# First modulation of a two-block transformer: weight blocks as the stationary operand, condition columns moving

**Profile.** The page is one execution under the profiler, slowest core; times in us unless marked ns, Lnnn a source line. Parts: engine busy times, 40 slices in busy tenths (PEclk is TensorE's granted clock), DMA queues, the critical chain, the costliest instruction groups (busy, mean ns, idle before and its releaser), DMA issues.

```text
span 3096.1 us, 45987 instructions
## 1 busy us (share of the span) xinstructions
PE 3007.1 (97%) x18914; PEld 2692.5 (87%) x18914; DVE 2103.8 (68%) x2247; ACT 970.9 (31%) x1027; POOL 703.4 (23%) x614
## 2 busy tenths in 40 slices
PE   8999999999999999999998899999999999999999
PEld 5778889988887888878888699899989999999999
DVE  5864359767279533795637766687797868768764
ACT  2112232212131121221215333343544334354443
POOL 1220100124114010130201022231462313227110
PEclk9999999999999999999999999999999999999999
DMA  7543235322245332453623387586647868755564
GB/s 265 190 150 95 95 94 193 137 97 81 100 131 196 117 95 95 131 196 109 207 96 123 123 261 242 183 273 218 204 158 249 257 201 276 239 180 196 160 189 150
DMA packets 501666, 522.74 MB, mean 169 GB/s; under 512 B 15733, under 2 KB 433831, under 8 KB 501479
## 3 DMA queue, kind: packets, MB, share of 16 engines
q1 hardware_dynamic: 498536, 513.76, 50.2%
q0 software_dynamic: 2944, 6.32, 1.0%
HBM read 518.97 MB, written 1.05 MB: 168 GB/s over the span
## 4 chain that ended last, share of the span: by engine, by line
PE 78%; DVE 15%; ACT 3%; issue 3%; DMA 1%; POOL 0%; SPq 0%; DVEq 0%; ACTq 0%
PE ps L2292 23%; PE ps L2378 15%; PE ps L2468 13%; PE ps L2320 8%; PE ps L2492 7%; DVE wl L1278 4%; DVE acc L1232 3%; PE ps L2357 2%; DVE lnp L1232 2%; ACT wh L850 2%; PE ps L2336 2%; PE ps L2405 1%; DVE mraw L1239 1%; PE ps L2738 1%; PE ps L2770 1%
## 5 line engine op out<-in xcount | busy, mean ns | idle before, releaser
L1278 DVE TENSOR_TENSOR wl<-wraw,wh 128x2048 fp32r<-128x2048 f32 x341 | 825.4, 2421 | 516.1 <-ACT wh L850 511.5
L850 ACT ACTIVATE wh<-wraw 128x2048 fp32r<-128x2048 f32 x341 | 652.5, 1914 | 905.4 <-PE ps L2378 378.8
L2292 PE MATMUL ps<-xh,wh 128*128 128x512 f32 (+1 forms) x1504 | 554.7, 369 | 15.2 <-DVE wl L1278 14.9
L2292 PE MATMUL ps<-xh,wl 128*128 128x512 f32 (+1 forms) x1504 | 550.3, 366 | 0.0
L2292 PE MATMUL ps<-xl,wh 128*128 128x512 f32 (+1 forms) x1504 | 550.1, 366 | 0.0
L2468 PE MATMUL ps<-xh,wh 128*128 128x258 f32 x1408 | 405.1, 288 | 11.3 <-DVE wl L1278 7.7
L690 POOL CAST hh<-ht 128x256 f32 (+1 forms) x176 | 143.7, 817 | 1172.3 <-DVE ht L1668 848.1
L2468 PE MATMUL ps<-xh,wl 128*128 128x258 f32 x1408 | 400.6, 285 | 0.0
L2468 PE MATMUL ps<-xl,wh 128*128 128x258 f32 x1408 | 399.7, 284 | 0.0
L1232 DVE SCALAR_TENSOR_TENSOR acc<-mraw,svec,acc 128x1024 f32<-128x1024 f32 x259 | 347.6, 1362 | 6.1 <-DVE prea L1317 0.4
L2292 PEld LDWEIGHTS ps<-xh,wh 128*128 128x128 f32 x1504 | 285.4, 190 | 62.8 <-DVE wl L1278 17.0
(11 more groups left out here) (443 smaller groups left out, 5465.1 us busy)
## 6 DMA issues: line engine op xcount, KB each, us to landing
wraw<-in_ffn_w_in SPq DMA_DIRECT2D x352, 512.0 KB, 4.7
wraw<-in_ffn_w_out SPq DMA_DIRECT2D x176, 512.0 KB, 4.2
mraw<-in_ada_w SPq DMA_DIRECT2D x72, 1024.0 KB, 6.0
mraw<-in_w_mod SPq DMA_DIRECT2D x64, 1024.0 KB, 6.1
wraw<-in_gmlp_w_in SPq DMA_DIRECT2D x48, 512.0 KB, 4.2
wraw<-in_mix_w_in SPq DMA_DIRECT2D x48, 512.0 KB, 4.5
wraw<-in_gmlp_w_out SPq DMA_DIRECT2D x24, 512.0 KB, 3.9
first_w<-in_w_mod SPq DMA_DIRECT2D x8, 1024.0 KB, 10.9
```

Of the source, the lines that this page charges most:

```text
L850: act.activation(wh[:, slot], wraw[:, slot], ACT.Copy).then_inc(whi_done, 1)
L1278: dve.tensor_tensor(wl[:, slot], wraw[:, slot], wh[:, slot].bitcast(F32), ALU.subtract)\
L2292: m = pe.matmul(ps[:, bank, 0:width], a, b, start=k == p == 0, stop=k == KD - 1 and p == 2)
```

**Starting point.**

| what | value |
|---|---|
| median of 3 runs | 3098.36 us |
| the profiled execution's own time | 3097.77 us |
| its span in the trace | 3096.1 us |
| TensorE busy | 3007.1 us, 97% |
| VectorE busy | 2103.8 us, 68% |
| share of TensorE in the chain that ended last | 78% |
| first product of the first modulation | starts at 7.91 us |
| transposes of `x` in that chain | start at 39.18 us, take 1.90 us |
| factor `prea` computed | starts at 41.90 us |
| transfers from 8 to 44 us | 367 to 422 GB/s in every 4 us |

**Computes.**

```python
def modulation(cond, w_mod, b_mod):
    m = jax.nn.silu(cond) @ w_mod + b_mod      # (1024) @ (1024 x 9216)
    return jnp.split(m[..., None, :], N_MOD, axis=-1)

def modulate(x, shift, scale):
    return x * (1.0 + scale) + shift

m_lat = modulation(c, w_mod[i], b_mod[i])
m_ctx = modulation(c_ctx, w_mod[i], b_mod[i])
x_lat = ffn_sublayer(x_lat, m_lat[0], m_lat[1], m_lat[2], ...)
x_ctx = ffn_sublayer(x_ctx, m_ctx[0], m_ctx[1], m_ctx[2], ...)
```

**Patch.** Each load's sixteen 128x128 blocks become the stationary operand, and the two condition columns move over them, so the sums come out as columns, 16 to a section in one PSUM bank. The bias is brought into the same columns first, by eight products of the bias rows with a 2x2 identity, the first of which clears the bank. VectorE's addition of the bias rows, the turning of rows to columns and their semaphores go. The transposes of `x` move from behind the eighth load's products to in front of them.

```diff
--- before.py
+++ after.py
@@ -326,7 +326,7 @@
         mraw_full = [sem("mraw_full0"), sem("mraw_full1")]
         mod_used = sem("mod_used")
         first_full = [sem("first_full%d" % i) for i in range(6)]
-        first_used, first_bias, first_rows = sem("first_used"), sem("first_bias"), sem("first_rows")
+        first_used, first_bias = sem("first_used"), sem("first_bias")
         bias_full, bias_used = sem("bias_full"), sem("bias_used")
         cols_ready, mcol_done = sem("cols_ready"), sem("mcol_done")
         fold_ready = sem("fold_ready")
@@ -1578,10 +1578,7 @@
                         dve.tensor_copy(wst[:, 4 * half:4 * half + 4].rearrange("p a b -> p (a b)"), ps[:, half])\
                             .then_inc(wst_ready, 1)
                 dve.wait_ge(first_used, 4 * (sec + 1))
-                dve.wait_ge(first_bias, 16)
-                dve.tensor_tensor(gate[0:nc_, sec], ps[0:nc_, 4 + 2 * sec:6 + 2 * sec].rearrange("p a b -> p (a b)"),
-                                  gate[0:nc_, sec], ALU.add).then_inc(first_rows, 1)
-                dve.wait_ge(cols_ready, sec + 1)
+                dve.sem_inc(cols_ready, 1)
                 dve.tensor_copy(modc[:, 0, sec, 0:nc_], ps[:, 4 + 2 * sec, 0:nc_ * KD].rearrange("p (k c) -> p c k", c=nc_))\
                     .then_inc(mcol_done, 1)
                 if sec == 0:
@@ -2400,11 +2397,20 @@
             for n in range(8):
                 sec, q = divmod(n, 4)
                 pe.wait_ge(first_full[n % 6], 16 * (n // 6 + 1))
-                for half in range(2):
-                    for jj in range(2):
-                        m = pe.matmul(ps[0:nc_, 4 + 2 * sec + half], svec[:, cs, 2 * q + jj],
-                                      first_w[:, n % 6, jj, half * 512:(half + 1) * 512],
-                                      start=q == jj == 0, stop=q == 3 and jj == 1)
+                if n == 7:
+                    pe.wait_ge(wst_ready, 2)
+                    pe.wait_ge(x_full, 16)
+                    transposes(subs[0], 0)
+                if q == 0:
+                    pe.wait_ge(first_bias, 16)
+                    for kc in range(KD):
+                        pe.matmul(ps[:, 4 + 2 * sec, nc_ * kc:nc_ * (kc + 1)], gate[0:nc_, sec, kc * P:(kc + 1) * P],
+                                  ident[0:nc_, 0:nc_], start=kc == 0, stop=False, skip_group_check=True)
+                for jj in range(2):
+                    for kc in range(KD):
+                        m = pe.matmul(ps[:, 4 + 2 * sec, nc_ * kc:nc_ * (kc + 1)],
+                                      first_w[:, n % 6, jj, kc * P:(kc + 1) * P], svec[:, cs, 2 * q + jj],
+                                      start=False, stop=q == 3 and jj == 1, skip_group_check=True)
                 m.then_inc(first_used, 1)
                 if n == 2:
                     pe.wait_ge(ws_full, 16)
@@ -2413,17 +2419,6 @@
                                          ht[:, g // 4, (g % 4) * P:(g % 4 + 1) * P], ident[:])
                         if g % 4 == 3:
                             m.then_inc(wst_ps, 1)
-                if n == 7:
-                    pe.wait_ge(wst_ready, 2)
-                    pe.wait_ge(x_full, 16)
-                    transposes(subs[0], 0)
-                if n in (4, 7):
-                    pe.wait_ge(first_rows, 1 + n // 7)
-                    for kc in range(KD):
-                        m = pe.transpose(ps[:, 4 + 2 * (n // 7), nc_ * kc:nc_ * (kc + 1)], gate[0:nc_, (n // 7), kc * P:(kc + 1) * P],
-                                         ident[0:nc_, 0:nc_])
-                    m.then_inc(cols_ready, 1)
-
             pe.wait_ge(mcol_done, 2)
             pe.wait_ge(x_full, 32)
             transposes(subs[0], 1)
```

**Effect.** The edit cost 1.0% of the run time.

The changed kernel takes 3127.89 us (median of 4 runs, 3126.77 to 3136.34) against 3097.6 us (4 runs) of the kernel before on the same chip: ratio 1.0103, 95% interval 1.009 to 1.0116. That is slower by about 30 us. One of the four runs lies 8 us above the other three, and no trace of it is kept. The profiled execution spans 3125.0 us, 28.9 us more than before.

What follows compares the result with a forecast made beforehand. TensorE was taken to bound the start; at the low clock, 60.5 us for 30.8, doubled transposes and some 3 us behind them made 36 us later, 3134. Predicted 3132 us, range 3096 to 3138.

Steps and rivals of the forecast that it cites:

- TensorE bounds the start: Until the first modulated input, TensorE runs without a gap from 7.91 us; every microsecond there moves the end one for one.
- The price of a record, by the nearest row: Block products: 0.105 us a record from one-column products, 26.9 us for 256 records; 0.21 us each at the low clock.
- The clock stays low under two-column products: First modulation: likelier than not the clock stays at 1.2 GHz, so 288 records take 60.5 us instead of 30.8.
- the transposes may raise the clock for part of the stretch: Transposes between the two-column products may raise the clock for part of the stretch; the time would then lie between.
- What follows the stretch: Behind the stretch, the context's transposes and the first feed-forward products start at the low clock, some 3 us.
- The transposes within the stretch: The two sets of transposes inside the stretch, 1.0 and 1.9 us, double at the low clock.
- At the full clock: The stretch to the first modulated input takes 32.3 us against 30.8, about 1.5 us later, 3100 us.
- The other side that was named: Block records take perhaps 0.06 us, weights' arrival near 29 us bounds, 3089 us; chance of over 0.2% faster 0.10.

**Why the prediction was right.**

**The main cause.** The change makes the kernel slower because its two-column products leave TensorE's clock at 1.2 GHz for nearly the whole of the first modulation. The 256 block records and 32 bias records take 58.5 us; the products and turnings that they replace took 30.8 us. With the two condition columns repeated to 128, moving over the same blocks, the clock rose at 17.5 us, the factor that everything waits for came at 48.4 us instead of 72.1, and the kernel took 3105.0 us instead of 3127.89. In one and the same kernel, with idle products put between the blocks, sixteen two-column block records took 3.21 us where the granted clock is recorded at 0.50 and 1.70 us where it is recorded at 1.00. What it is in the two-column stream that keeps the clock low was not isolated: 64 columns left it low for most of the stretch too.

**TensorE bounds the start, so all of it reaches the end.** Right in the main. The first feed-forward product moved by 31.9 us, and the profiled span by 28.9. The shift is still 32.1 us at the last spatial product of the gated mixer (778.7 against 810.8 us) and 28.9 us where attention begins (1687.6 against 1716.5). Between the two, TensorE waits at two sublayer boundaries, and the clock fell in the kernel before: mean granted clock 0.91 from 880 to 900 us, 0.94 and 0.97 from 1250 to 1290 us, and 1.00 in the same places 32 us later in the changed kernel. What those low stretches withheld is (0.09 + 0.06 + 0.03) x 20 = 3.6 us of the full clock, about the 3.2 us given back. That this is the reason was read from the two traces and not tried.

**The price of a record, by the nearest row.** The prediction took 0.105 us a record from one-column products with a full stationary block, and doubled it for the low clock. Measured 0.106 and 0.214. The Trainium skill, page "TensorE: Matmul & The Clock Gate", section "LDWEIGHTS (loading the stationary operand)", puts a weight load at about columns / 1.2 ns, from which the estimate for 128 columns is 107 ns. The high-clock records agree, at 106 ns, and the low-clock ones took twice that.

**The clock stays low under two-column products.** Right, and it was the step that carried the forecast. The reason given, that the new form streams only two columns between loads, was a judgement: the nearest products of the kernel before, with one moving column, last only 1.68 us in a row. The forecast of 60.5 us for the 288 records was 2 us too long, since the last 32 ran at the high clock, behind the transposes of the latent input: 3.67 us instead of 6.6. The prediction had said that the transposes may raise the clock for part of the stretch; behind the eight of `w_s` the records stayed slow, in the sixteen of `x` the clock rose. The Trainium skill, page "TensorE: Matmul & The Clock Gate", section "Part 4: PE-mode transpose", says that the full clock doesn't engage for transposes. This trace says otherwise: nothing but sixteen transposes ran from 64.74 to 68.11 us, the rise is recorded at 67.8 us, and the next records came at 0.115 us after 0.214 ahead of them. They don't do it every time: with twelve idle products put at the start, the same sixteen transposes (3.52 us) and the last 32 block records behind them (6.63 us) all ran at a recorded 0.50.

**What follows the stretch.** The forecast put 3 us on the context's transposes and the first feed-forward products. The transposes cost 1.7 us more (3.63 against 1.94); the products began at the high clock and cost nothing. The transposes within the stretch cost 2.3 us more, where doubling had made it 2.9. Together with the 2 us above and the 3 us given back later, this is why the kernel lost 30 and not 36 us. These three sizes were forecast somewhat too high, and the part given back was not forecast; no error hid another.

**At the full clock the change would be no gain either.** The prediction put it at 1.5 us slower. No run had the two-column form at the high clock throughout. With 128 columns moving the factor came 6.5 us later than in the kernel before (48.40 against 41.90 us): the blocks and the bias took 37.5 us against 30.8, of which the low clock at the start cost some 4.5 (3.75 against 1.98 us for equal bias products, 13.68 against 10.91 for equal blocks); the rise came at 17.5 us and not at 12, as in the kernel before. An estimate for the high clock alone, from these traces: 256 two-column block records of 0.106 us and 32 bias records (1.87 us for sixteen, measured with idle products ahead) make 30.9 us; 64 old records of 0.433 us (10.39 us for 24) and the two turnings make 28.9 us. So the new form would be 2 us slower there, near the forecast. The reason is in the spacing of records: an old product of 512 moving columns was two records of 0.433 us and covered four blocks of 128x128, 0.22 us a block; a block held stationary is two records of 0.106 us, 0.21 us. In these float32 products moving a block and loading it cost nearly the same, so the turn of the roles saves next to nothing, and the bias products cost more (3.7 us) than the two turnings they replace (1.2 us).

**The other side that was named.** Records of 0.06 us, with the weights' arrival as the new bound, did not occur: sixteen block records took 1.68 us at the least, at the high clock, 0.105 us a record.

**What to carry to other kernels.**

Before making a large matrix the stationary side of a thin product, count both sides: here a float32 block cost as much to load as to move, so the gain is only what the turned output saves. Then ask how long the new stream runs with few moving columns, and whether the clock will hold under it; here 23 of the 30 us came back with the clock, and the swap itself gained nothing. A stretch ahead of the first change of clock that the trace lists has to be judged by the spacing of equal records, not by the printed clock.

**What the runs showed of the hardware that was not expected.**

- More moving work made the kernel faster: 64 times as many columns over the same blocks took 23 us off (3127.89 to 3105.0 us). With 64 columns the clock was high in two parts of the stretch, but the time didn't change measurably (3127.66 us).
- Work put between doesn't hold the clock by being there: with 48 products of 128 columns among the block products, and twelve ahead of them, the clock stayed at 0.50 from 13 us to the transposes of `x`, and the kernel took 3147.49 us, 20 us more than the changed one.
- Once up, the clock fell under two-column products that ran without a gap: at about 13.8 us with idle products ahead, and at 71.3 us in the changed kernel, with block records still running.
- The printed clock read 1.00 over 60 us of records at half speed: the trace lists the clock only from its first change on, at 67.8 us, and 1.00 is printed ahead of it.
